# Buffers of a fused attention and recurrence layer placed by when they come free and at multiples of 128 bytes, three chunks of W_out read aside, one product moved ahead of its scan

## The chip, the core and the metric

The kernel runs on one core of one Trainium2 chip. The metric is the time of one execution in device microseconds. Five engines work side by side, each in its own order: TensorE (matmuls, PE in the views, its weight loads PEld), VectorE (DVE), ScalarE (ACT), GpSimd (POOL) and SyncE (SP, which here only issues DMAs). They meet at semaphores.

## The reference

A decoder layer on 2048 tokens of width 1024, all in float32:

```python
h = rmsnorm(x, ln_gain)
q, k, v, g_attn, x_lru, g_lru = split(h @ w_in)          # 1024, 256, 256, 1024, 1024, 1024 columns
y_attn = swa_sink_attention(rope(q), rope(k), v, sinks)  # 16 query heads of 64, 4 key heads, window 128
u = causal_depthwise_conv(x_lru, conv_w, conv_b)         # width 4
y_lru = rg_lru(u, ...)                                   # gates r, i; h_t = a_t h_(t-1) + sqrt(1-a_t^2) i_t u_t
y = concat([rmsnorm(y_attn * silu(g_attn)), rmsnorm(y_lru * silu(g_lru))])
out = rmsnorm(x + y @ w_out, final_gain)
```

## The kernel before

**Precision.** TensorE multiplies in the type fp32r. Each factor is split in a high part (written by ScalarE, rounded to fp32r) and a low part (the rest, written by VectorE), and a product is three matmuls: high x high, high x low, low x high.

**First phase** (`phase_a`). Four quarters of 512 tokens, each with four iterations, one per key head: 16 iterations `n`. An iteration projects nine groups of 128 columns of `w_in` (XL0, XL1, GL0, GA0, GA1, GL1, and KVG, Q0, Q1 for the next iteration), each as 8 blocks of the width x 3 matmuls of 512 columns (`project`, L1600) into one of four PSUM banks of `ring`. Between them TensorE makes the recurrent gates (`gates`, L1677), the scores of four blocks (`score`, L1639, two halves of the array at once, 256 columns), turns the probabilities (`turn_p`, L1650) and multiplies them by v (`weigh_v`, L1663). In the first quarter weights are split anew and stored; later they are loaded back. The recurrent channels of an iteration are two units, 0 and 1: `lru_scan(u)` (L1427) is the recurrence on VectorE, `gate_l(u)` (ScalarE, L953) the tanh of its gate, `silu_l(u)` (VectorE, L1395) the product that makes the silu of it and frees the gate's bank, `lru_gate(u)` the last product. A bank of the ring goes to the group four places on. In quarters 1 to 3 `silu_l(1)` counts three places at once (`ring_dve.three()`), and group Q0 needs the first of them: TensorE's Q0 waits for `silu_l(1)`. VectorE runs in that place, in every iteration but the last, `lru_scan(1)`, `silu_l(1)`, `lru_gate(1)`.

**Second phase** (`phase_b`): the output projection, 16 blocks of 128 tokens by 16 chunks `e` of 128 rows of `w_out`, six matmuls of 512 columns for each chunk and block (`multiply`, L223), in `STEPS` = 8 steps of two blocks. The chunks of `w_out` are made ready once, during the last iterations and the handover: SP loads a chunk into one of three slots of `w_raw` (`load_w`), ScalarE writes its high part (`high_w`, L164), VectorE its low part (`low_w`, L169), into `split` (chunks 0 to 7) and `wo_rest` (chunks 8 to 15). A slot comes free with the low part of the chunk three before. At the handover ScalarE waits for `ya_done`, `ya_out` and `yl_out`, the last iteration's y tiles stored in DRAM, raises `over`, and writes chunk 8, since `wo_rest` lies on tiles of the first phase, the y tiles among them; SP loads chunk 11 after `over`. In this handover VectorE also sums the squares of y (`sum_y`, L216) and TensorE adds them across partitions (L2051).

**Where tiles lie.** Tiles are placed one behind the other, each start rounded up to 32 bytes; the second phase's own tiles begin where the common ones end and lie over the first phase's. The program's first tile starts at byte 1152 of a partition, a multiple of 128. Its starts, modulo 128 bytes, of what TensorE reads, from the sizes in the code:

| tile | what it is to TensorE | start mod 128 |
|---|---|---|
| `ident` | moving operand of all transposes | 0 |
| `w_hi`, `w_lo`, `split` (h, later W_out), `y_own`, `wo_rest` | projections, moving and stationary | 96 |
| `k_hi`, `k_lo`, `q_hi`, `q_lo` | scores | 32 |
| `v_hl`, `dv_hl`, `p_hi`, `p_lo` and copies | probabilities by v; `p_hi`, `p_lo` the gates of unit 1 | 32 |
| `v_carry` | its zeros warm TensorE up at the start | 32 |
| `u_hi`, `u_lo`, `gw_hi`, `gw_lo` | gates of unit 0, gate weights | 64 |

What puts everything behind `ident` off a multiple of 128 are `ones` (4 bytes) and `egain` (64 bytes). All slices that TensorE takes of these tiles step by 512 or 2048 bytes, so a tile's start is that of all its slices; only `p_sb`, stationary in the transposes, has rows of 516 bytes.

Of the kernel before, what the change touches and what calls it, by code (L numbers as in the profile page):

```python
# [30 lines left out]
P = 128  # L31
# [96 lines left out]

class OutProjection:


    def __init__(self, nc, both, b, w_out, y_dram):
# [4 lines left out]
        self.y_lo = [both.y_own[:, 1, :, :], blocks(both.w_lo[:, 0:2, :])]  # L137
        self.first = both.split[:, :, :, :].rearrange("p q w (c d) -> p q w c d", c=4)
# [96 lines left out]
def hymba_kernel(nc, x, x_turned, ln_gain, w_tiles, sinks, w_gates, w_out, final_gain, channel_params, out_gains,  # L235
# [6 lines left out]
    with ExitStack() as top:  # L242
# [22 lines left out]
        both.y_own = sb("y_own", [P, 2, EC, P], F32R)  # L265

# [8 lines left out]
def phase_a(nc, top, block, both, signals_b, proj, x, x_turned, ln_gain, w_tiles, sinks, w_gates,  # L275
# [11 lines left out]
    with ExitStack() as ctx:  # L287
# [13 lines left out]

        xs = sb("x_stat", [P, 4])
# [3 lines left out]
        cosT, sinT, kraw, swp = (both.rope[:, i, :] for i in range(4))  # L306
        prev_mask = sb("prev_mask", [P, GQ, BLK], U8)
        cap = sb("cap", [P, 2, BLK])
        sink_all = sb("sink_all", [P, KV * GQ])
        sink_pairs = sink_all[:, :].rearrange("p (j s) -> p j s", s=2)  # L310
        prm = sb("prm", [P, NPRM, LRU_W // P])
# [4 lines left out]
        kc_ol = sb("kc_ol", [P, KV, BLK])  # L316
        k_carry, o_low = kc_ol[0:HD], kc_ol[HD:]
        vraw = sb("vraw", [P, 1 + NBLK, HD])
        v_hl = sb("v_hl", [P, 1 + NBLK, 2 * HD], F32R)
        dvraw = sb("dvraw", [P, NBLK, HD])  # L320
        dv_hl = sb("dv_hl", [P, NBLK, 2 * HD], F32R)
        v_carry = sb("v_carry", [P, KV, HD])
        qraw = sb("qraw", [P, T])
        qrot = sb("qrot", [P, T])
        q_hi = sb("q_hi", [P, 2, T], F32R)
        q_lo = sb("q_lo", [P, 2, T], F32R)

        s_sb = sb("s_sb", [P, 2, GQ, BLK + 1])
        p_sb = sb("p_sb", [P, 2, GQ, BLK + 1])
        smax = sb("smax", [P, 2, 4, GQ])  # L330
        sden = sb("sden", [P, 2, 2, GQ])
# [4 lines left out]
        o_sb = sb("o_sb", [P, 2, BLK])  # L336
        ya = sb("ya", [P, 2, T])
        xl = sb("xl", [P, CONV - 1 + T])
        cu = [sb(f"cu{u}", [P, T]) for u in range(UNITS)]
        u_hi = sb("u_hi", [P, T], F32R)  # L340
        u_lo = sb("u_lo", [P, T], F32R)
# [3 lines left out]
        ra = [sb(f"ra{u}", [P, T]) for u in range(UNITS)]  # L345
        a2 = sb("a2", [P, T])
        ri_all = sb("ri", [P, UNITS, T])
        ri = [ri_all[:, u, :] for u in range(UNITS)]
        gl = sb("gl", [P, T])
        hs = [sb(f"hs{u}", [P, T]) for u in range(UNITS)]  # L350
# [1830 lines left out]
```

## Time and profile before

| | us |
|---|---|
| median of 3 runs | 1372.2 (1370.55 to 1372.82) |
| the profiled execution | 1370.58 |
| its span in the profile | 1369.0 |
| iterations of the first quarter | 63.8 each |
| iterations of quarters 1 to 3 | 60.7 to 61.5 each |
| output projection after the handover | from about 1040 to the end |

The views tell the start of an instruction in us from the span's start and its duration. Matmuls overlap: a row of several goes from the first's start to the last's end, and what one costs in a stream is the time from start to start.

### The profile page before, as it was taken

The numbers are of one execution on the slowest core, as the hardware profiler recorded it, in microseconds if no ns is written. First come the engines' busy times: TensorE is split into PE (matmuls) and PEld (weight loads), VectorE is DVE, ScalarE is ACT, GpSimd is POOL, SyncE is SP. The second block draws the span as 40 slices with busy tenths as digits, with TensorE's granted clock in tenths as the row PEclk, the third lists the DMA queues.
The fourth block names the chain that finished last, engine by engine and source line by source line (L and its number), as shares of the span: only waits on it lengthen the run. The fifth ranks groups of instructions, "written<-read, shape, count | busy, mean of one in ns | idle before, by whom it ended". The sixth has DMA issues, their size and how long they took to land.

```text
span 1369.0 us, 22275 instructions
## 1 busy us (share of the span) xinstructions
PE 1348.3 (98%) x6692; PEld 1100.6 (80%) x6692; DVE 978.3 (71%) x1724; ACT 845.7 (62%) x1729; POOL 217.7 (16%) x247
## 2 busy tenths in 40 slices
PE   8999999999999999999999999999989999999998
PEld 7777777888888888788888888888877888888886
DVE  5998989969787877868787867868686444434442
ACT  7888797967777685867777585766764221322120
POOL 2020212122130312213030212213020000000000
PEclk9999999999999999999999999999999999999999
DMA  9766768675756676675757655454535423323220
GB/s 328 261 225 243 273 220 296 248 167 212 186 191 183 216 202 177 202 190 188 190 200 197 230 199 199 151 192 170 189 125 184 138 94 90 103 81 121 62 93 31
DMA packets 101746, 247.96 MB, mean 181 GB/s; under 512 B 9520, under 2 KB 45488, under 8 KB 101680
## 3 DMA queue, kind: packets, MB, share of 16 engines
q1 hardware_dynamic: 94656, 222.51, 50.5%
q0 software_dynamic: 7024, 24.65, 5.3%
q8 instruction: 31, 0.51, 0.1%
q14 instruction: 35, 0.29, 0.1%
HBM read 184.21 MB, written 62.92 MB: 181 GB/s over the span
## 4 chain that ended last, share of the span: by engine, by line
PE 71%; DVE 6%; ACT 5%; issue 3%; DMA 1%; ACTq 0%; DVEq 0%; POOL 0%; POOLq 0%
PE ring L1600 39%; PE acc_b L223 12%; PE ring L223 11%; PE ps_tv L1663 3%; PE ps_s L1639 2%; PE ring L1677 1%; DVE hs L1427 1%; PE ps_tv L1650 1%; ACT p_sb L910 1%; ACT ri L967 1%; DVE o_sb L1362 1%; DVE ri L1415 1%; PE ps_tv L1639 1%; ACT L991 1%; ACT ya L896 1%
## 5 line engine op out<-in xcount | busy, mean ns | idle before, releaser
L1600 PE MATMUL ring<-split,w_hi 128*128 128x512 f32 x2288 | 716.8, 394 | 3.0 <-DVE gl L1395 1.8
L1600 PEld LDWEIGHTS ring<-split,w_hi 128*128 128x128 f32 x2288 | 421.2, 188 | 100.7 <-issue 9.9
L1600 PE MATMUL ring<-split,w_lo 128*128 128x512 f32 x1144 | 446.1, 390 | 0.0
L1600 PEld LDWEIGHTS ring<-split,w_lo 128*128 128x128 f32 x1144 | 214.8, 188 | 45.8
L691 POOL TENSOR_SCALAR_AFFINE_SELECT p_hi_c<-p_hi 128x512 fp32r<-128x512 f32 x64 | 42.7, 667 | 502.9 <-ACT p_hi L918 502.9
L910 ACT ACTIVATE p_sb<-s_sb,smax 128x129 f32<-128x129 f32 x256 | 99.6, 391 | 0.6
L1893 ACT ACTIVATE w_hi<-res 128x1024 fp32r<-128x1024 f32 x15 | 15.9, 1060 | 132.3 <-DVE res L1966 132.3
L223 PE MATMUL acc_b<-wo_rest,y_own 128*128 128x512 f32 x384 | 90.3, 392 | 4.5 <-DVE rms L1951 3.6
L223 PE MATMUL ring<-split,y_own 128*128 128x512 f32 x384 | 91.6, 392 | 0.0
L1384 DVE SCALAR_TENSOR_TENSOR cu<-xl,prm,cu 128x512 f32<-128x512 f32 x96 | 72.2, 752 | 24.3 <-ACT cu L937 17.7
L223 PEld LDWEIGHTS acc_b<-wo_rest,y_own 128*128 128x128 f32 x384 | 72.1, 189 | 20.3 <-DVE rms L1951 3.7
L223 PEld LDWEIGHTS ring<-split,y_own 128*128 128x128 f32 x384 | 71.4, 188 | 14.7
L1966 DVE SCALAR_TENSOR_TENSOR res<-acc_b,rms,res 128x1024 f32<-128x1024 f32 x15 | 19.3, 1284 | 80.7 <-PE acc_b L223 80.6
L223 PE MATMUL ring<-split,w_hi 128*128 128x512 f32 x256 | 70.4, 397 | 0.0
L223 PE MATMUL acc_b<-wo_rest,w_hi 128*128 128x512 f32 x256 | 69.7, 389 | 0.0
L691 POOL TENSOR_SCALAR_AFFINE_SELECT p_lo_c<-p_lo 128x512 fp32r<-128x512 f32 x64 | 60.2, 941 | 50.4 <-DVE p_lo L1353 49.4
L1876 POOL DMA_DIRECT2D out_d<-res x15 | 8.0, 536 | 322.7 <-DVE res L1976 281.2
L1362 DVE TENSOR_TENSOR o_sb<-ps_tv,kc_ol 64x256 f32<-64x256 f32 x128 | 53.5, 418 | 5.2
L1324 DVE COPY_PREDICATED s_sb<-prev_mask,ps_s 128x512 f32<-128x512 uint8 x48 | 35.8, 745 | 29.5 <-ACT s_sb L902 28.7
L223 PEld LDWEIGHTS acc_b<-wo_rest,w_hi 128*128 128x128 f32 x256 | 48.1, 188 | 10.0
L223 PEld LDWEIGHTS ring<-split,w_hi 128*128 128x128 f32 x256 | 47.9, 190 | 9.9 <-issue 0.2
L923 ACT ACTIVATE kc_ol<-ps_tv 64x512 f32<-64x512 f32 x64 | 37.9, 593 | 28.5 <-PE ps_tv L1663 26.4
(253 smaller groups left out, 2414.4 us busy)
## 6 DMA issues: line engine op xcount, KB each, us to landing
w_hi<-w_split_scratch SPq DMA_DIRECT2D x108, 512.0 KB, 3.3
w_lo<-w_split_scratch SPq DMA_DIRECT2D x108, 512.0 KB, 4.8
w_raw<-w_tiles_d SPq DMA_DIRECT2D x36, 512.0 KB, 4.5
w_split_scratch<-w_hi SPq DMA_DIRECT2D x36, 512.0 KB, 5.1
w_split_scratch<-w_lo SPq DMA_DIRECT2D x36, 512.0 KB, 5.9
y_scratch<-hs POOLq DMA_DIRECT2D x32, 256.0 KB, 6.2
y_scratch<-ya POOLq DMA_DIRECT2D x16, 512.0 KB, 8.6
rows<-y_scratch SPq DMA_DIRECT2D x8, 1024.0 KB, 7.5
```

The costliest lines, as they stand in the source:

```text
L223: last = self.nc.tensor.matmul(banks[:, ACC[s, g][h], :], y[s][:, e, :], self.wo(e, low)[:, h * (D // 2):(h + 1) * (D // 2)], start=(e % ( ...
L691: nc.gpsimd.affine_select(out=dst[:, :, :], in_=f(src[:, :, :]), compare_op=ALU.is_ge, fill=0.0, base=0, pattern=[[0, GQ], [1, BLK]], chan ...
L910: nc.scalar.activation(p_sb[:, b % 2, h, :], s_sb[:, b % 2, h, :], ACT.Exp, bias=smax[:, b % 2, 0, h:h + 1], accum_out=sden[:, b % 2, 0, h ...
L923: nc.scalar.activation(o_low, ps_v[HD:, :, :], ACT.Copy).then_inc(*o_lowdone.one())
L1324: nc.vector.copy_predicated(s, prev_mask[:, :, :], scores_of(b)[:, :, 0:BLK]).then_inc(*s_sel.one())
L1362: nc.vector.tensor_tensor(o_sb[s * HD:(s + 1) * HD, :, :], pair(ps_v[0:HD], s), pair(o_low, s), ALU.add).then_inc(*o_sum.one())
L1384: stt(out=cu[u][:, :], in0=xl[:, tap:tap + T], scalar=prm[:, C_W0 + tap, bass.ds(G, 1)], in1=cu[u][:, :], op0=ALU.mult, op1=ALU.add).then_ ...
L1600: last = mm(bank(r), w[:, i % WSLOTS, k, :], h[:, par, k, :], start=(k == 0 and j == 0), stop=(k == KC - 1 and j == 2))
L1639: last = mm(scores_of(b)[:, 2 * half + j, :], v[rows, j, b * BLK:(b + 1) * BLK], k[rows, b * BLK:(b + 2) * BLK], start=(i == 0), stop=(i = ...
L1663: last = mm(ps_v[:, :, :], v[:, b, :], p[:, :, :], start=(i == 0), stop=(i == 3))
L1893: nc.scalar.activation(junk, res[:, s, :], ACT.Square, accum_out=stat[:, s, 0:1]).then_inc(*b.sq_done.one())
L1966: stt(out=r, in0=acc_of(s, g), scalar=rms[:, s, 2, g:g + 1], in1=r, op0=ALU.mult, op1=ALU.add).then_inc(*b.added.one())
```

## The change

Four things at once.

1. The order of the tiles in SBUF is new. `ones` grows to 128 bytes and stands with `egain` and `rms` (64 bytes each) behind the large common tiles; in the first phase what TensorE reads stands first, tiles that come free early ahead of those that come free late, and tiles of odd sizes behind. By the rule above, every tile of the table starts at a multiple of 128 afterwards.
2. `res` and `fgain` are placed first in the second phase, over `q_hi`, `q_lo`, `krot` and part of `k_hi`, and `wo_rest` behind them. Chunks 7, 8 and 9 of `w_out` are loaded into `res` and `fgain` instead of the slots, as soon as the last scores are made; blocks 0 and 1 of x and the final gain are loaded there after the low parts of chunks 7, 8 and 9.
3. The common gate `over` goes. ScalarE waits ahead of each high part for the first-phase tiles that it is written over; VectorE waits for `yl_out` ahead of the low part of chunk 15, SP for the y stores ahead of the second block's y load, which moves behind chunks 13 to 15.
4. In quarters 1 to 3, but for the last iteration, VectorE runs `silu_l(1)` ahead of `lru_scan(1)`; the first quarter keeps the order.

```diff
+ASIDE = (7, 8, 9)
+    def raw(self, e):
+        return self.aside[e] if e in ASIDE else self.both.w_raw[:, e % WSLOTS, :]
     def load_w(self, sp, e):
         if e >= WSLOTS:
-            sp.wait_ge(*self.b.wo_low.at(e - WSLOTS, 1))
-        sp.dma_start(self.both.w_raw[:, e % WSLOTS, :], self.w_out[0, e * P:(e + 1) * P, :]
+            sp.wait_ge(*self.b.wo_in[e % WSLOTS].at(e // WSLOTS - 1, 1))
+            if e not in ASIDE:
+                front = e - WSLOTS if e - WSLOTS not in ASIDE else e - 2 * WSLOTS
+                sp.wait_ge(*self.b.wo_low.at(front, 1))
+        sp.dma_start(self.raw(e), self.w_out[0, e * P:(e + 1) * P, :]
                      ).then_inc(*self.b.wo_in[e % WSLOTS].one())
...
         both.ident = sb("ident", [P, P])
-        both.ones = sb("ones", [P, 1])
-        both.egain = sb("egain", [P, EC])
         both.w_raw = sb("w_raw", [P, WSLOTS, D])
...
         both.y_own = sb("y_own", [P, 2, EC, P], F32R)
+        both.ones = sb("ones", [P, 2 * EC])[:, 0:1]
+        both.egain = sb("egain", [P, EC])
+        both.rms = sb("rms", [P, EC])[:, 0:12].rearrange("p (s i g) -> p s i g", s=2, i=3)
...
-                else:
+                elif q == 0:
                     lru_scan(1)
                     silu_l(1)
+                    lru_gate(1)
+                else:
+                    silu_l(1)
+                    lru_scan(1)
                     lru_gate(1)
...
-        proj.rest = sb("wo_rest", [P, EC // 2, 2, D], F32R)
+        rms = both.rms
         res = sb("res", [P, 2, D])
         fgain = sb("fgain", [P, D])
-        rms = sb("rms", [P, 2, 3, 2])
+        proj.rest = sb("wo_rest", [P, EC // 2, 2, D], F32R)
         stat = sb("stat", [P, 2, 4])
+        proj.aside.update(zip(ASIDE, (res[:, 0, :], res[:, 1, :], fgain[:, :])))
...
-            for e in range(7, 10):
+            sp.wait_ge(*a.scores.at(NITER, 0))
+            for e in ASIDE:
                 proj.load_w(sp, e)
-            proj.load_w(sp, 10)
-            sp.wait_ge(b.over, 1)
-            proj.load_w(sp, 11)
+            for e in range(10, 13):
+                proj.load_w(sp, e)
+            sp.wait_ge(*b.wo_low.at(7, 1))
             load_x(0, 0)
-            proj.load_w(sp, 12)
-            proj.load_y(sp, 1, 0)
             for e in range(13, EC):
                 proj.load_w(sp, e)
+            sp.wait_ge(*a.ya_out.at(NITER, 0))
+            for u in range(UNITS):
+                sp.wait_ge(*a.yl_out[u].at(NITER, 0))
+            proj.load_y(sp, 1, 0)
+            sp.wait_ge(*b.wo_low.at(8, 1))
             load_x(0, 1)
+            sp.wait_ge(*b.wo_low.at(9, 1))
...
-            act.wait_ge(*a.ya_done.at(NITER, 0))
-            act.wait_ge(*a.ya_out.at(NITER, 0))
-            for u in range(UNITS):
-                act.wait_ge(*a.yl_out[u].at(NITER, 0))
-            act.sem_inc(b.over, 1)
+            act.wait_ge(*a.scores.at(NITER, 0))
             proj.high_w(act, 8)
             proj.square_y(act, 0, 1, 0)
+            act.wait_ge(*a.one_minus.at(NITER, 0))
+            act.wait_ge(*a.ring_ready.at(NITER - 1, R_I1 + 1))
             proj.high_w(act, 9)
             proj.square_y(act, 0, 1, 1)
+            act.wait_ge(*a.i_x.at(NITER, 0))
             proj.high_w(act, 10)
+            act.wait_ge(*a.scanned.at(NITER, 0))
+            act.wait_ge(*a.yl_done.at(NITER, 0))
             proj.high_w(act, 11)
             root_y(0, 0)
-            for e in range(12, EC):
+            proj.high_w(act, 12)
+            act.wait_ge(*a.pv.at(NITER, 0))
+            act.wait_ge(*a.ya_done.at(NITER, 0))
+            for e in range(13, EC):
                 proj.high_w(act, e)
...
-            for e in range(13, EC):
+            for e in range(13, EC - 1):
                 proj.low_w(dve, e)
+            for u in range(UNITS):
+                dve.wait_ge(*a.yl_out[u].at(NITER, 0))
+            proj.low_w(dve, EC - 1)
```

`high_w` and `low_w` read `self.raw(e)` instead of the slot. The new order of the first phase's tiles is: `q_hi`, `q_lo`, `krot`, `k_hi`, `k_lo`, `qraw`, `qrot`, `a2`, `gw_raw`, `gw_hi`, `gw_lo`, `u_hi`, `u_lo`, `vraw`, `dvraw`, `v_carry`, `cu`, `ra`, `ri`, `gl`, `v_hl`, `dv_hl`, `p_hi`, `p_lo`, `p_hi_c`, `p_lo_c`, `p_sb`, `s_sb`, `xl`, `kc_ol`, the small ones, `hs`, `ya`.

## Rows read from the trace of the kernel before

**Rows 1.** The page's part 1: busy us, share of the span, instructions.
```profile
PE 1348.3 (98%) x6692; PEld 1100.6 (80%) x6692; DVE 978.3 (71%) x1724; ACT 845.7 (62%) x1729; POOL 217.7 (16%) x247
```
**Rows 2.** Windows: us, busy time by engine (instructions), granted clock, DMA share, GB/s.
```profile
94.71:158.51 63.80, 62.69 (x322) 50.43 (x321) 58.92 (x96) 53.29 (x107) 12.05 (x13) 1.00 0.70 250
406.21:467.39 61.18, 60.88 (x314) 49.51 (x313) 48.07 (x92) 44.48 (x98) 12.90 (x15) 1.00 0.63 192
1046.00:1346.00 300.00, 300.00 (x1350) 248.85 (x1348) 135.01 (x211) 77.45 (x100) 7.81 (x15) 1.00 0.29 91
```
**Rows 3.** Waits, whole span: who for whom: us, times, longest.
```profile
PEld ring L1600 <- DVE gl L1395: 3.2, 6, 0.5
```
**Rows 4.** Timeline of PE at the handover: start us, us; [idle before <-releaser].
```profile
1024.04 1.85 PE L223 MATMUL acc_b<-wo_rest,y_own 128*128 128x512 f32 x6 [3.61 <-DVE rms L1951]
...
1038.55 0.73 PE L223 MATMUL acc_b<-wo_rest,y_own 128*128 128x512 f32 x2 [0.94 <-DVE wo_rest L169]
```
**Rows 5.** Timeline of PE in the projection.
```profile
1106.85 11.04 PE L223 MATMUL acc_b<-wo_rest,y_own 128*128 128x512 f32 x48
1117.73 1.07 PE L223 MATMUL ring<-split,w_hi 128*128 128x512 f32 x4
```
**Rows 6.** Timeline of PE, score pairs; four pairs between these two left out.
```profile
113.07 0.28 PE L1639 MATMUL ps_tv<-k_hi,q_hi 64*128 64x256 f32 x2
...
113.67 0.28 PE L1639 MATMUL ps_tv<-k_hi,q_lo 64*128 64x256 f32 x2
```
**Rows 7.** Timeline of PE after its stall, and the window over it.
```profile
1025.68 1.91 PE L223 MATMUL ring<-split,w_hi 128*128 128x512 f32 x4
1027.38 1.06 PE L223 MATMUL ring<-split,w_lo 128*128 128x512 f32 x2
...
1025.40:1028.70 3.30, 3.30 (x10) 2.56 (x9) 3.20 (x6) 2.16 (x3) 0.00 (x0) 0.50 0.76 298
```
**Rows 8.** Timeline of PE in the prologue; by line: duration ns min/median/max.
```profile
7.54 0.38 PE L1576 MATMUL ps_tv<-ident,rows 128*128 128x128 f32 x2
7.75 0.61 PE L1567 MATMUL ps_tv<-v_carry 128*128 128x128 f32 x4
...
L1576 PE MATMUL ring<-ident,rows x4: 272/273/300, 6.9 to 7.2; 128*128 128x128 f32 x4
...
L1567 PE MATMUL ps_tv<-v_carry x36: 275/275/582, 1.3 to 11.8; 128*128 128x128 f32 x36
```
**Rows 9.** Timeline of ACT and of DVE around `silu_l(1)`, iteration 5.
```profile
389.44 0.57 ACT L953 ACTIVATE gl<-ring 128x512 f32<-128x512 f32 x1
...
390.75 1.27 DVE L1427 TENSOR_TENSOR_SCAN hs<-ra,h_carry,ri 128x512 f32<-128x512 f32 x1
...
392.14 0.69 DVE L1395 SCALAR_TENSOR_TENSOR gl<-gl,ring 128x512 f32<-128x512 f32 x1
```
**Rows 10.** Timeline of PE: transposes and the group behind them; iterations 5 and 12.
```profile
391.98 0.60 PE L1650 MATMUL ps_tv<-ident,p_sb 128*128 128x128 f32 x4
392.88 0.73 PE L1600 MATMUL ring<-split,w_hi 128*128 128x512 f32 x2 [0.30 <-DVE gl L1395]
...
399.38 0.60 PE L1650 MATMUL ps_tv<-ident,p_sb 128*128 128x128 f32 x4
399.74 0.71 PE L1600 MATMUL ring<-split,w_hi 128*128 128x512 f32 x2
...
819.14 0.60 PE L1650 MATMUL ps_tv<-ident,p_sb 128*128 128x128 f32 x4
819.77 0.70 PE L1600 MATMUL ring<-split,w_hi 128*128 128x512 f32 x2
```
**Rows 11.** Timeline of ACT and DVE at the handover: chunks 8 and 10.
```profile
1021.38 1.15 ACT L164 ACTIVATE wo_rest<-w_raw,egain 128x1024 fp32r<-128x1024 f32 x1 [3.35 <-POOLq L740]
...
1022.56 1.28 DVE L169 SCALAR_TENSOR_TENSOR wo_rest<-w_raw,egain,wo_rest 128x1024 fp32r<-128x1024 f32 x1 [3.97 <-ACT wo_rest L164]
...
1029.02 1.28 DVE L169 SCALAR_TENSOR_TENSOR wo_rest<-w_raw,egain,wo_rest 128x1024 fp32r<-128x1024 f32 x1
```

More of the change, by code:

```diff
@@ L137, in __init__ @@
         self.y_lo = [both.y_own[:, 1, :, :], blocks(both.w_lo[:, 0:2, :])]
+        self.aside = {}
         self.first = both.split[:, :, :, :].rearrange("p q w (c d) -> p q w c d", c=4)
@@ L299, in signal @@
             return s
-        xs = sb("x_stat", [P, 4])
-        rs_row = sb("rs_row", [P, P])
-        table_sink = sb("table_sink", [P, 1])
[L306 to L311, printed above, removed]
+        q_hi = sb("q_hi", [P, 2, T], F32R)
+        q_lo = sb("q_lo", [P, 2, T], F32R)
         krot = sb("krot", [HD, BLK + T])
@@ L314, in phase_a @@
         k_lo = sb("k_lo", [P, BLK + T], F32R)
[L316 to L322, printed above, removed]
         qraw = sb("qraw", [P, T])
         qrot = sb("qrot", [P, T])
[L325 to L331, printed above, removed]
+        a2 = sb("a2", [P, T])
+        gw_raw = sb("gw_raw", [P, UNITS, P])
+        gw_hi = sb("gw_hi", [P, UNITS, P], F32R)
+        gw_lo = sb("gw_lo", [P, UNITS, P], F32R)
+        u_hi = sb("u_hi", [P, T], F32R)
+        u_lo = sb("u_lo", [P, T], F32R)
+        vraw = sb("vraw", [P, 1 + NBLK, HD])
+        dvraw = sb("dvraw", [P, NBLK, HD])
+        v_carry = sb("v_carry", [P, KV, HD])
+        cu = [sb(f"cu{u}", [P, T]) for u in range(UNITS)]
+        ra = [sb(f"ra{u}", [P, T]) for u in range(UNITS)]
+        ri_all = sb("ri", [P, UNITS, T])
+        ri = [ri_all[:, u, :] for u in range(UNITS)]
+        gl = sb("gl", [P, T])
+        v_hl = sb("v_hl", [P, 1 + NBLK, 2 * HD], F32R)
+        dv_hl = sb("dv_hl", [P, NBLK, 2 * HD], F32R)
         p_hi = sb("p_hi", [P, GQ, BLK], F32R)
@@ L335, in phase_a @@
         p_lo_c = sb("p_lo_c", [P, GQ, BLK], F32R)
-        o_sb = sb("o_sb", [P, 2, BLK])
-        ya = sb("ya", [P, 2, T])
+        p_sb = sb("p_sb", [P, 2, GQ, BLK + 1])
+        s_sb = sb("s_sb", [P, 2, GQ, BLK + 1])
         xl = sb("xl", [P, CONV - 1 + T])
-        cu = [sb(f"cu{u}", [P, T]) for u in range(UNITS)]
-        u_hi = sb("u_hi", [P, T], F32R)
-        u_lo = sb("u_lo", [P, T], F32R)
         by_token = lambda w: w[:, :, :].rearrange("p h t -> p (h t)")
         u_parts = [(u_hi[:, :], u_lo[:, :]), (by_token(p_hi), by_token(p_lo))]
[L345 to L350, printed above, removed]
+        kc_ol = sb("kc_ol", [P, KV, BLK])
+        k_carry, o_low = kc_ol[0:HD], kc_ol[HD:]
+        prev_mask = sb("prev_mask", [P, GQ, BLK], U8)
+        cap = sb("cap", [P, 2, BLK])
+        smax = sb("smax", [P, 2, 4, GQ])
+        sden = sb("sden", [P, 2, 2, GQ])
         x_carry = sb("x_carry", [P, LRU_W // P, CONV - 1])
         h_carry = sb("h_carry", [P, LRU_W // P, 1])
-        gw_raw = sb("gw_raw", [P, UNITS, P])
-        gw_hi = sb("gw_hi", [P, UNITS, P], F32R)
-        gw_lo = sb("gw_lo", [P, UNITS, P], F32R)
+        xs = sb("x_stat", [P, 4])
+        rs_row = sb("rs_row", [P, P])
+        table_sink = sb("table_sink", [P, 1])
+        sink_all = sb("sink_all", [P, KV * GQ])
+        sink_pairs = sink_all[:, :].rearrange("p (j s) -> p j s", s=2)
+        o_sb = sb("o_sb", [P, 2, BLK])
+        prm = sb("prm", [P, NPRM, LRU_W // P])
+        hs = [sb(f"hs{u}", [P, T]) for u in range(UNITS)]
+        ya = sb("ya", [P, 2, T])
+        cosT, sinT, kraw, swp = (both.rope[:, i, :] for i in range(4))
         ring = both.ring
@@ L1762, in phase_a @@
         done.yl_out = yl_out
-        done.zeroed = zeroed
+        done.scores, done.pv, done.one_minus, done.i_x = scores, pv, one_minus, i_x
+        done.scanned, done.yl_done = scanned, yl_done
         return done
@@ L1805, in signals_of_phase_b @@
         sem("half_" + s) for s in ("product", "added", "sq", "mean", "root", "normed", "out"))
-    b.over, b.fgain_in, b.settled = sem("phase_a_over"), sem("fgain_in"), sem("settled_b")
+    b.fgain_in, b.settled = sem("fgain_in"), sem("settled_b")
     return b
```

4 lines of the change are left out of this document (2 added, 2 removed).

## The prediction, made before the changed kernel was run

> **What bounds the kernel now.** I read the page's busy line first: TensorE is busy 98% of the span [rows 1]. A busy share says nothing of the rate, and not where in the span the others come near, so next the stages. In an iteration of the first quarter VectorE is busy 58.92 of 63.80 us, almost as much as TensorE; in a later one 48.07 of 61.18; in the output projection 135 of 300 [rows 2]. So TensorE sets the pace, with VectorE close behind in the first quarter alone. TensorE hardly waits: the view of waits gives its weight loads 3.2 us in six waits for line 1395, `silu_l(1)` [rows 3], and the order of time one stall of 3.61 us where the projection begins [rows 4]. If a large gain is to be had, it is in the rate of the matmuls.
>
> The rate, start to start: 48 matmuls of 512 columns take 10.88 us, 226.7 ns each [rows 5]. [...]
>
> **The change, part by part.**
>
> *Starts at multiples of 128.* Nothing is added; every fp32r operand moves. [...] That saves 11.3 ns per stream. One iteration has 9 groups x 8 x 3 = 216 streams, 16 in `weigh_v`, 24 score pairs and 6 gate pairs, 262 in all: 2.96 us. What it is worth depends on who is next late.
> - Prologue: 72 streams, 0.8 us, half of it behind VectorE's low parts: 0.4.
> - First quarter, 4 iterations: VectorE's 58.92 us stay, so an iteration of 60.84 would ask 97% of it. Bounds 0 and 2.96 each; I take half, 1.5: 6.0.
> - Quarters 1 to 3, 11 iterations: VectorE goes from 79% to about 83%, so most of the 2.96 comes through; counted with the silu below.
> - Last iteration up to its handover to VectorE, some 40 us: 1.9.
> - Projection after 1038.55 us: 16 blocks x 16 chunks x 6 = 1536 streams, 23 chunk passes of 6 done by then, 1398 left: 15.8. VectorE and ScalarE are under half busy there, and cover nothing that would come out.
>
> [...]
>
> *Second silu ahead of its scan.* On VectorE the scan started at 390.75 and `silu_l(1)` at 392.14, to 392.83 [rows 9]; group Q0, whose bank waits for that silu in quarters 1 to 3, started at 392.88, 0.90 after the transposes ahead of it, where Q1 started 0.36 after its own [rows 10]: 0.54 lost, in six iterations [rows 3]. In the five others the pair of rows is 819.14 and 819.77, 0.63: 0.27 lost, that the view of waits does not list [rows 10]. Swapped, the silu starts 1.39 us earlier if its tanh is there: ScalarE's L953 ended at 390.01, 0.74 before the scan [rows 9]. The scan and its copy are then 0.7 later, in front of `lru_gate`, `gate_o(0)`, `add_o(1)`; the three together end where they ended, so `low_p(2)` and the softmax behind them don't move, and the POOL store only sees the same gate. Without the alignment this returns the wait: 6 x 0.54 + 5 x 0.27 = 4.6, 0.42 an iteration. With it, TensorE reaches Q0 about 1.2 us sooner (104 streams from GA0 to there), wants 1.62 and gets 1.39, so 0.23 stays: an iteration gives 2.96 + 0.42 - 0.23 = 3.15. I take off 0.3 for waits that a faster TensorE newly meets (a guess between 0 and the 1.1 it waits per iteration in the first quarter, 63.80 less 62.69 [rows 2]): 2.85 x 11 = 31.4.
>
> *Chunks 7 to 9 aside, and no common gate.* Before, ScalarE waited 3.35 us, from 1018.03 to 1021.38, because `over` needs all y stores landed [rows 11]. After it, VectorE runs low part 8 at 1022.56 to low part 10 at 1030.30 almost without idle time [rows 11], chunk 13 is loaded behind low part 10, and TensorE starts it at 1038.55 [rows 4]. Now ScalarE waits there for the last scores only, so its high part 8 moves up by that wait, and the line behind it to 1038.55 shifts as one: 3.3 gained. The clock's dip goes with the stall, but TensorE waits for VectorE again right after it, so it is not counted twice. Below that: nothing, if the transfers come late.
> The new waits. SP waits for the last scores before chunks 7 to 9, with 10 to 12 behind them; those need low parts 4 to 6, later anyway. SP waits for low part 7 before block 0 of x, with 13 to 15 behind, which need 10 to 12. The second block's y load now stands behind 13 to 15 and waits for the y stores; it is issued about two low parts later than before, but ScalarE, which reads it first, waits for the product that ends with chunk 15 anyway. VectorE waits for the recurrent stores before low part 15; ScalarE had seen them all landed at 1021.38 [rows 11], eight low parts before. ScalarE's other new waits name the last iteration's gates, scans and sums, on which the chunks of the projection that it serves at that point have been waiting anyway. The three early loads are 1.5 MB beside idle DMA time, ahead of nothing on SP. All of these I cost at nothing; were the y load late, it would show as one stall ahead of the second step, and cost no more than the 3.3 of this part.
>
> *Order of buffers else*: no instruction changes.
>
> **Sum.** 0.4 + 6.0 + 31.4 + 1.9 + 3.3 + 15.8 = 58.8 off the profiled execution's 1370.58 (span 1369.0 and 1.6 around it): 1311.8. The median of the three runs is 1.6 above that execution, so I forecast **1313**.
>
> **The rivals.**
> *The alignment does nothing* (a fixed cost per fp32r matmul). For: no row shows an aligned fp32r stream, and starts of 32, 64 and 96 cost alike. [...] Left: 4.6 + 3.3 = 7.9 off 1372.2, giving 1364; between 1361 and 1371 as the silu and the handover deliver.
> *The alignment works, but VectorE and ScalarE take over.* Iterations of the first quarter stay at 63.8, those after shrink by 1.2 us only; 0.4 + 13 + 3.3 + 15.8 = 32.5: about 1340. For: VectorE's 92% in the first quarter. Against: 79% after it, and silus ahead.
> *Slower: an aligned start costs more.* No row shows an fp32r stream that starts at a multiple of 128, so the sign is not certain. Price by the nearest rows: the one difference by start that the trace has is 112 against 107 ns, 5 ns a matmul [rows 8]; with the other sign on some 5700 streams it is +28, less the 7.9 above: 1392. It decides from 7.9/5700 = 1.4 ns per stream on, where it eats the other gains. Against: 32, 64 and 96 are alike, and the sign of the only such pair is the other one.
>
> **How the numbers follow.** Forecast 0.53, no effect of alignment 0.36, take-over 0.06, slower 0.05. The first case's own range is 1299 (213.3 ns a stream: 2.1 x 5700 = 12 more, and a little more in the first quarter) to 1328 (nothing of the first quarter comes through, and each later iteration loses 1.1 instead of 0.3: 6 + 9). It alone leaves out too much, so the range goes on into the first rival, to 1367, which leaves out its poorer third and the slower case: 1299 to 1367. About 0.2% (2.7 us) is what a measurement here can tell from no change. Faster: 0.53 + 0.06 + 0.26 of the 0.36 = 0.85; within: 0.08; slower: 0.05 + 0.02 = 0.07.
>
> **What would show it.** Alignment: 48 projection matmuls in 10.3 to 10.4 us instead of 10.88, score pairs at 108 to 110 ns; unchanged gaps prove the first rival at once. Silu: line 1395's wait gone from the L1600 view, silu before scan on VectorE. Handover: no wait on the POOL queue ahead of ScalarE's chunk 8, chunk 13 at least 3 us earlier after the last score. Take-over: gaps of 215 and yet iterations over 60 us, with VectorE or ScalarE ahead of TensorE in the waits. I am wrong if the gaps stay, or lie between.

## The result, and the profile after

| us | before | after |
|---|---|---|
| median of 4 runs | 1372.51 (1370.55 to 1372.84) | 1360.78 (1359.56 to 1361.32) |
| the profiled execution | 1370.58 | 1361.32 |
| its span | 1369.0 | 1359.7 |
| start of the first iteration | 30.83 | 31.16 |
| iterations 0 to 3 | 253.0 | 253.1 |
| iterations 4 to 14 | 670.75 | 665.78 |
| last iteration's start to the end | 414.4 | 409.7 |

The ratio is 0.9914, 95% interval 0.9899 to 0.9929: about 0.9% faster, 11.7 us by the medians. The forecast was 58.8 us off, to 1313. The four lower rows are from the starts of the 16 iterations in the two traces; what the spans lost, 9.3 us, is the 5.0 of iterations 4 to 14 and the 4.7 behind them, less 0.4 elsewhere. (The rest of the 11.7 is that the profiled execution of before was one of its faster ones, and that of after its slowest.)

Part 1 of the page of after (busy us, share of the span, instructions), beside [rows 1]:

```profile
PE 1343.9 (99%) x6692; PEld 1099.6 (81%) x6692; DVE 977.7 (72%) x1724; ACT 846.3 (62%) x1729; POOL 217.9 (16%) x247
```

The windows of after over an iteration of the first quarter, one of the second and a stretch of the output projection, beside [rows 2]:

```profile
95.01:158.85 63.84, 62.71 (x321) 50.42 (x320) 58.95 (x96) 53.30 (x107) 12.09 (x13) 1.00 0.70 250
405.33:465.91 60.58, 60.58 (x313) 49.46 (x312) 48.02 (x92) 44.63 (x98) 12.83 (x15) 1.00 0.64 194
1046.00:1346.00 300.00, 300.00 (x1350) 248.79 (x1349) 129.79 (x205) 72.71 (x95) 8.07 (x15) 1.00 0.29 93
```

In the first quarter nothing moved. An iteration of the second is 0.6 us shorter, and TensorE is busy in all of it. Its busy time fell as well, from 60.88 to 60.58, but the matmuls have not become faster: within the groups of the projections they start 227.7 ns apart in the mean of the trace, before 227.5. What is gone are the waits between groups. In the projection 1350 matmuls take 300 us, as many as before. The rate itself, on the timeline of PE in the projection of after, for 48 matmuls of 512 columns, beside [rows 5]:

```profile
1119.86 1.07 PE L236 MATMUL acc_b<-wo_rest,w_hi 128*128 128x512 f32 x4
...
1130.74 0.62 PE L236 MATMUL ring<-split,y_own 128*128 128x512 f32 x2
```

From start to start 10.88 us, to the hundredth what [rows 5] has: 226.7 ns each. Five score pairs take 0.59 us, before 0.60. So the alignment, the part that was to bring 51 of the 58.8 us (all but the 7.9 that the forecast gave to the other two) brought nothing.

The other two parts show. Second silu (line 1414 now, the scan 1446), on the timelines of DVE, ACT and PE of after, iteration 5, beside [rows 9, 10]:

```profile
390.53 0.68 DVE L1414 SCALAR_TENSOR_TENSOR gl<-gl,ring 128x512 f32<-128x512 f32 x1
391.12 1.27 DVE L1446 TENSOR_TENSOR_SCAN hs<-ra,h_carry,ri 128x512 f32<-128x512 f32 x1
```
```profile
389.18 0.58 ACT L972 ACTIVATE gl<-ring 128x512 f32<-128x512 f32 x1
```
```profile
391.71 0.60 PE L1674 MATMUL ps_tv<-ident,p_sb 128*128 128x128 f32 x4
392.06 0.70 PE L1624 MATMUL ring<-split,w_hi 128*128 128x512 f32 x2
```

The tanh ends 0.77 us ahead of the silu, the silu at 391.21, and group Q0 starts 0.35 us behind the start of the transposes, where it was 0.90 [rows 10]. Handover, on the timelines of PE and ACT of after (idle time before an instruction and its releaser in brackets), beside [rows 4, 11]:

```profile
1016.15 1.66 PE L236 MATMUL acc_b<-wo_rest,y_own 128*128 128x512 f32 x6 [0.32 <-DVE rms L1992]
...
1019.87 1.65 PE L236 MATMUL acc_b<-wo_rest,y_own 128*128 128x512 f32 x6 [0.68 <-DVE wo_rest L182]
...
1022.48 3.03 PE L236 MATMUL acc_b<-wo_rest,y_own 128*128 128x512 f32 x12 [0.59 <-DVE wo_rest L182]
...
1029.43 1.52 PE L236 MATMUL acc_b<-wo_rest,y_own 128*128 128x512 f32 x6
```
```profile
1013.36 1.14 ACT L177 ACTIVATE wo_rest<-res,egain 128x1024 fp32r<-128x1024 f32 x1
```

ScalarE writes chunk 8 with no wait ahead of it. TensorE's stall of 3.61 us is 0.32, two of 0.68 and 0.59 stand behind it, the granted clock is 1.00 from 1015 to 1030 us, and chunk 13 (at 1029.43) starts 79.44 us after the last iteration began, where it was 83.95.

### The profile page after: what moved, and what is told of

The parts are those of the page before. It is cut to its first block, busy times and chain, and to the rows that moved or that the text cites. A ratio compares the mean times of both kernels' runs of the same rounds, so it can differ in the third digit from the quotient of the medians.

```text
span 1359.7 us, 22292 instructions
## 1 busy us (share of the span) xinstructions
PE 1343.9 (99%) x6692; PEld 1099.6 (81%) x6692; DVE 977.7 (72%) x1724; ACT 846.3 (62%) x1729; POOL 217.9 (16%) x247
## 4 chain that ended last, share of the span: by engine, by line
PE 83%; DVE 4%; ACT 3%; issue 2%; DVEq 0%; ACTq 0%; POOL 0%; POOLq 0%
PE ring L1624 48%; PE acc_b L236 13%; PE ring L236 12%; PE ps_tv L1687 3%; PE ps_s L1663 2%; PE ps_tv L1674 2%; PE ring L1701 2%; PE ps_tv L1663 1%; ACT p_sb L929 1%; DVE hs L1446 1%; DVE w_lo L1132 1%; DVE o_sb L1381 0%; PE ring L1636 0%; PE acc_b L2096 0%; ACT ri L986 0%
```

## The experiments

Two questions: which part of the change gave what, and why the forecast's 11.3 ns per matmul did not come. Ratios are to runs of before on the same chip in the same session; each stream kernel ran once.

### One part at a time

The starts alone: the kernel before with a pad behind each tile of odd size (the same edit in each of the three places that define `sb`).

```diff
 def sb(name, shape, dt=F32):
-    return top.enter_context(nc.sbuf_tensor(name, shape, dt))
+    tile = top.enter_context(nc.sbuf_tensor(name, shape, dt))
+    over = -(-int(np.prod(shape[1:])) * (1 if dt == U8 else 4) // 32) * 32 % 128
+    if over:
+        top.enter_context(nc.sbuf_tensor(name + "_pad", [P, (128 - over) // 4], F32))
+    return tile
```

> The kernel before with one change: a pad behind each tile whose size is no multiple of 128 bytes, so that all that TensorE reads starts at one. Theory A (a fixed cost per matmul, the start does nothing): same time as before, 1370.5 to 1373, projection matmuls at 226.7 ns, iterations of quarters 1 to 3 at 60.7 and 61.2 us as before. Rival (placement brings something that the matmuls' spacing does not show, and the shorter iterations of the kernel after come from it): iterations at 60.5 and 60.6, about 1367. Forecast's own theory: 1320 or less.

Measured: 1370.38 against 1371.82, ratio 0.9992 (0.9983 to 1.0001): no difference that the measurement can tell. Its window over iteration 6 (counted from 0):

```profile
405.68:466.87 61.19, 60.91 (x313) 49.52 (x312) 48.03 (x92) 44.52 (x98) 12.89 (x15) 1.00 0.62 192
```

TensorE is busy 60.91 us of 61.19, before 60.88 of 61.18 [rows 2]. The starts, by themselves, bring nothing that shows here.

The silu alone: the kernel before with the order of two lines.

```diff
-                else:
+                elif q == 0:
                     lru_scan(1)
                     silu_l(1)
                     lru_gate(1)
+                else:
+                    silu_l(1)
+                    lru_scan(1)
+                    lru_gate(1)
```

> The kernel before with one change: in quarters 1 to 3 the second silu runs ahead of its scan. Theory A: all of what the iterations gained comes from here: eleven iterations of 60.5 and 60.6 us, 5.0 us off, 1367.5 by the median. Rival (half of it is the placement): iterations between, 1369 to 1371.

Measured: 1365.77 against 1371.82, ratio 0.9961 (0.9947 to 0.9975). The same iteration:

```profile
403.52:464.10 60.58, 60.58 (x314) 49.48 (x312) 48.04 (x92) 44.61 (x98) 12.82 (x15) 1.00 0.62 194
```

That is after's 60.58, with the tiles where they were before. Iterations 4 to 14 take 665.74 us, after's 665.78: all of that gain, 5.0 us, is the silu's. The median came out 1.7 below the 1367.5 expected; in the trace the first four iterations are 1.2 us shorter than before's, and their lengths scatter (below).

The handover alone: the kernel after, with the scan ahead of the silu again and 32 bytes behind `ident`.

```diff
+        shift = sb("shift", [P, 8])
         both.w_raw = sb("w_raw", [P, WSLOTS, D])
...
-                    silu_l(1)
                     lru_scan(1)
+                    silu_l(1)
```

> The kernel after with two parts undone: the scan ahead of the silu again, and all starts 32 bytes past a multiple of 128; left are the order of tiles, the chunks aside and the gate taken away. Theory: the handover is worth 4.7 us, from the last iteration's start to the end 409.7 instead of 414.4, and 1371.8 - 4.7 = 1367.1. Rival (the forecast's 3.3): 1368.5. Iterations of quarters 1 to 3 at 60.7 and 61.2 as before, either way.

Measured: 1364.82 against 1370.85, ratio 0.9951 (0.9937 to 0.9965). From the last iteration's start to the end 409.8 us; iterations at 60.8 and 61.2. By the trace it is 4.6 us, the theory's 4.7; the median moved by 6.0, with the first quarter's scatter in it (below). By the traces silu and handover, 5.0 and 4.6, add up to the 9.3 of the spans within 0.3.

The gate put back into the kernel after, chunks still aside:

```diff
+            act.wait_ge(*a.ya_done.at(NITER, 0))
+            act.wait_ge(*a.ya_out.at(NITER, 0))
+            for u in range(UNITS):
+                act.wait_ge(*a.yl_out[u].at(NITER, 0))
             act.wait_ge(*a.scores.at(NITER, 0))
             proj.high_w(act, 8)
```

> The kernel after with one change: ScalarE waits ahead of chunk 8 of W_out for the last iteration's y tiles to be stored, as the common gate did before; chunks 7 to 9 are still loaded aside. Theory: the gate's wait is what the handover lost; it comes back as a wait of about 3.4 us of ScalarE, TensorE stalls there for 3 to 4 us, drops to a granted clock of 0.50 for some matmuls, and the time is 1360.8 + 4.4 = 1365. Rival (the early load of the chunks carries half of the gain): 1362 to 1363.

Measured: 1363.61, ratio 0.9943 (0.9929 to 0.9956), 2.8 over after's median; from the last iteration's start to the end 413.5 us, 3.8 more than after. The theory had 1365, the rival 1362 to 1363: the median lies between them, and the trace nearer the theory. Its PE and ACT at the handover:

```profile
1018.33 2.18 PE L236 MATMUL acc_b<-wo_rest,y_own 128*128 128x512 f32 x6 [3.98 <-DVE rms L1996]
1020.31 1.91 PE L236 MATMUL ring<-split,w_hi 128*128 128x512 f32 x4
```
```profile
1015.68 1.15 ACT L177 ACTIVATE wo_rest<-res,egain 128x1024 fp32r<-128x1024 f32 x1 [3.75 <-POOLq L759]
```

ScalarE's wait is back at 3.75 us, TensorE's stall at 3.98, and behind it four matmuls need 1.71 us to the next row's start (1022.02), 427 ns each at a granted clock of 0.50, as in [rows 7]. So of the handover's 4.7 us the gate is 3.8. The 0.9 left is the size of the wait at chunk 13 in the kernel before [rows 4], which is gone in this kernel too. By the code chunk 13 is loaded behind low part 10 before and after; what differs is the time from there to its high part. The load in the chain of before that ended last, and ScalarE's chunk 13 in after (its slot was freed at 1022.42, the end of low part 10):

```profile
1030.33 5.68 DMA w_raw<-w_out_d
```
```profile
1025.81 1.15 ACT L177 ACTIVATE wo_rest<-w_raw,egain 128x1024 fp32r<-128x1024 f32 x1 [1.46 <-DMA w_raw<-w_out_d]
```

That is 5.7 us before and 3.4 after. Before, the loads of chunk 12 and of the next y were issued just ahead of it, at 1027.72 and 1028.24; now chunk 12 is loaded long before and y behind chunk 15. Which of the two shortened it, and what the gate's going alone would bring with the loads in their old order, was not tried.

All parts but the starts: the kernel after, every operand but `ident` 32 bytes past a multiple of 128.

```diff
+        shift = sb("shift", [P, 8])
         both.w_raw = sb("w_raw", [P, WSLOTS, D])
```

> The kernel after with one change: a tile of 32 bytes behind ident, so that every other tile that TensorE reads starts 32 bytes past a multiple of 128; order of tiles, chunks aside, gate and silu as in the kernel after. Theory A (the start is nothing): 1360 to 1361.5, iterations at 60.44 and 60.57 us against 60.47 and 60.58. Rival (the aligned starts give what the padded kernel before hinted at, 1.4 us): 1362 to 1362.5. Forecast's own theory: over 1400.

Measured: 1360.81, ratio 0.9921 (0.9907 to 0.9935), after's time. The same iteration, as short as after's:

```profile
402.96:463.52 60.56, 60.56 (x314) 49.48 (x313) 48.03 (x92) 44.64 (x98) 12.88 (x15) 1.00 0.64 194
```

### What a matmul's rate hangs on

Matmuls by themselves, each form in a loop of its own. Its lines are told apart by form:

```python
L60  mm(bank[:, 0, :], wt[:, 0:P], mv[:, 0:512])            # start 0; L62 to L68: 4, 16, 32, 64 bytes on
L72  mm(bank[:, 1, 0:384], wt[:, 0:P], mv[:, 0:384])        # L74 256 columns, L76 128
L78  mm(bank[0:64, 4, :], wt[:, 0:64], mv[:, 0:512])        # L80 a stationary of 32 columns
L84  mm(bank[:, 7, :], wb[:, 0:P], mb[:, 0:512])            # bf16
L97  mm(bank[:, 2, 0:256], wt[:, 0:P], mv[:, 0:256])        # after idle time
```

> A kernel that holds nothing but streams of 48 matmuls each, with its output left zero: the whole computation is left out. It measures the start-to-start time of fp32r matmuls by the moving start (0, 4, 16, 32 and 64 bytes past a multiple of 128), the columns (512, 384, 256, 128), the stationary's start, width (128, 64, 32 columns) and rows (128, 64), with bf16 beside them, and, after idle time, at the lower granted clock. [...]

The timeline of PE in this kernel (start, us, form, count); then the stretch after idle time in two windows, 196 to 197 and 196 to 199 us:

```profile
76.78 8.50 PE L72 MATMUL bank<-mv,wt 128*128 128x384 f32 x48
85.12 5.91 PE L74 MATMUL bank<-mv,wt 128*128 128x256 f32 x48
90.87 5.47 PE L76 MATMUL bank<-mv,wt 128*128 128x128 f32 x48
96.18 11.21 PE L78 MATMUL bank<-mv,wt 128*64 128x512 f32 x48
...
129.54 10.53 PE L84 MATMUL bank<-mb,wb 128*128 128x512 bf16 x48
139.92 5.40 PE L86 MATMUL bank<-mb,wb 128*128 128x256 bf16 x48
```
```profile
195.46 1.86 PE L97 MATMUL bank<-mv,wt 128*128 128x256 f32 x7 [13.17 <-ACT raw L53]
...
195.46 3.78 PE L97 MATMUL bank<-mv,wt 128*128 128x256 f32 x16 [13.17 <-ACT raw L53]
```

All these start at multiples of 128, both operands. 384 columns take (85.12 - 76.78)/48 = 173.8 ns; 256 take 119.8; 512 took 226.7 in the second half of L60. That is 106.9 for the 256 columns from 256 to 512, which leaves 12.9 ns beyond what goes by columns, aligned as they are: the forecast's view, that a start off a multiple of 128 costs them, is out. bf16 takes 216.2 for 512 columns and 109.2 for 256 in the mean of the trace, some 2 beyond. At a granted clock of 0.50, nine matmuls of 256 columns take 1.92 us, 213.3 ns each, and 512 took (1027.38 - 1025.68)/4 = 425 [rows 7]: nothing beyond there, within the rounding. Streams at other starts took 229 to 237 ns, which no row of before has; a narrow stationary 230 to 232, not less, so the 12.9 do not go by the stationary's columns.

The second stream kernel puts a stream at start 0 between any two others.

```python
L61, L65, L73, L79, L83, L87  mm(bank[:, ...], wt[:, 0:P], mv[:, 0:512])
L63  mv[:, 8:520]                            # moving 32 bytes on
L71  wt[:, 8:P + 8], mv[:, 0:512]            # stationary 32 bytes on
L75  wt[:, 8:P + 8], mv[:, 8:520]            # both 32
L77  wt[:, 24:P + 24], mv[:, 24:536]         # both 96
L81  mv[:, 0:1024:2]                         # every second element
L85  mv[:, 0:1].broadcast_to([P, 512])       # one element 512 times
```

> Streams of 48 matmuls again, output left zero, the whole computation left out. Between streams at start 0 stand streams with the moving operand 4, 32 and 96 bytes past a multiple of 128, the stationary 32 past, both 32 past, both 96 past (as in the kernel before), the moving operand with every second element, and with one element read 512 times; last, fp32r in turn with bf16. The first stream kernel had 226.7 ns at start 0 and 229 to 237 at other starts, but also 230 to 232 at start 0 with a narrow stationary, so the starts' part is open. Theory A1 (the start is nothing, a stream holds the phase that it fell into): streams at start 0 differ among themselves as much as from the others. Theory A2 (other starts cost 2 to 10 ns): every stream at start 0 at 226.7, the others at 229 to 237. [...]

```profile
42.61 11.05 PE L61 MATMUL bank<-mv,wt 128*128 128x512 f32 x48
53.50 11.37 PE L63 MATMUL bank<-mv,wt 128*128 128x512 f32 x48
64.71 11.08 PE L65 MATMUL bank<-mv,wt 128*128 128x512 f32 x48
...
97.76 11.36 PE L71 MATMUL bank<-mv,wt 128*128 128x512 f32 x48
108.96 11.05 PE L73 MATMUL bank<-mv,wt 128*128 128x512 f32 x48
119.85 11.07 PE L75 MATMUL bank<-mv,wt 128*128 128x512 f32 x48
130.75 11.09 PE L77 MATMUL bank<-mv,wt 128*128 128x512 f32 x48
141.69 11.08 PE L79 MATMUL bank<-mv,wt 128*128 128x512 f32 x48
152.61 21.91 PE L81 MATMUL bank<-mv,wt 128*128 128x512 f32 x48
174.34 11.08 PE L83 MATMUL bank<-mv,wt 128*128 128x512 f32 x48
185.26 10.65 PE L85 MATMUL bank<-mv,wt 128*128 128x512 f32 x48
195.75 11.09 PE L87 MATMUL bank<-mv,wt 128*128 128x512 f32 x48
```

Start to start, over 48: 226.9 ns with both at 0 (L61), 233.5 with the moving operand 32 bytes on (L63), 233.3 with the stationary 32 bytes on (L71), and 227.1 and 227.9 with both 32 or both 96 on (L75, L77). Neither A1 nor A2: for this form, what counts is how far apart the two operands start. The kernel before had that distance at zero already: its table of starts has 96 and 96 for the projections, 32 and 32 for scores and probabilities. After has it at zero too.

On the 12.9 ns: every second element takes 453 ns, twice 226.7; one element read 512 times takes 218.5, 8 ns less than 226.7. So the time changes with how the moving operand is read; what the 12.9 are, this does not tell. In turn with bf16 a pair took 460 ns, more than the 442.9 of the two alone (226.7 and 216.2), with starts 421 and 39 ns apart; which of the two the rest belongs to was not shown.

The third steps the distance from 0 to 128 bytes.

```python
L57 mv[:, 0:512]   L59 mv[:, 1:513]   L61 mv[:, 2:514]   ...   L93 mv[:, 31:543]   L95 mv[:, 32:544]
L97  wt[:, 0:1].broadcast_to([P, P])         # stationary of one column; L99 both operands
L103 mv[:, 0:128].unsqueeze(1).broadcast_to([P, 4, 128])
```

> Streams of 32 fp32r matmuls, output left zero, the whole computation left out. The second stream kernel had 226.7 ns where the moving and the stationary operand start alike modulo 128 bytes (both 0, both 32, both 96) and 233 to 237 where they do not. This one steps the moving start from 0 to 128 bytes past the stationary's in steps of 4 to 8 bytes; then come a stationary of one column read 128 times, both operands of one column, a stationary of every second column, 128 moving columns read four times, and two streams with a stationary of 64 columns, starts equal and 64 bytes apart. Theory D (the distance between the two starts modulo 128 counts, and equal starts are the best case): 226.7 at 0 and 128 bytes, 228 to 238 between, nowhere under 226. [...]

```profile
17.43 7.42 PE L57 MATMUL bank<-mv,wt 128*128 128x512 f32 x32
24.69 7.73 PE L59 MATMUL bank<-mv,wt 128*128 128x512 f32 x32
32.26 7.62 PE L61 MATMUL bank<-mv,wt 128*128 128x512 f32 x32
...
158.80 7.63 PE L95 MATMUL bank<-mv,wt 128*128 128x512 f32 x32
166.27 7.58 PE L97 MATMUL bank<-mv,wt 128*128 128x512 f32 x32
```

226.9 ns at 0 (7.26 over 32), 236.6 at 4 bytes, between 229 (12 and 64 bytes) and 240 (120 bytes) at the 17 others, and 233.4 at 128, where 226.7 was expected. No distance is better than zero, and "modulo 128" is out. A stationary of one column took 231.9 ns, 128 moving columns read four times 226.9: neither is faster.

The fourth goes on in steps of 128 bytes: L57 to L69 are 0, 128, 256, 384, 512, 768 and 1024; L93 and L95 are bf16 at 32 and 128.

> Streams of 32 fp32r matmuls, output left zero, the whole computation left out. The moving start goes in steps of 128 bytes up to 1024 past the stationary's; then the stationary itself starts 128 and 256 bytes on, and the moving operand at, before and behind it; then 256 columns at distances of 0, 32, 128 and 256 bytes, and bf16 at 0, 32, 128 and 256. Theory E (the distance counts modulo 256): 226.7 ns at 0, 256, 512, 1024 and 233.4 at 128, 384, wherever the stationary starts. Rival (modulo 512): 233.4 at 256 too; against it, the output projection's second half ran at 226.7 with operands 256 bytes apart modulo 512. 256 columns: 120 at 0 and 256, more at 32 and 128. [...]

```profile
16.52 7.42 PE L57 MATMUL bank<-mv,wt 128*128 128x512 f32 x32
23.77 7.62 PE L59 MATMUL bank<-mv,wt 128*128 128x512 f32 x32
31.23 7.43 PE L61 MATMUL bank<-mv,wt 128*128 128x512 f32 x32
38.50 7.62 PE L63 MATMUL bank<-mv,wt 128*128 128x512 f32 x32
45.96 7.43 PE L65 MATMUL bank<-mv,wt 128*128 128x512 f32 x32
...
133.88 7.07 PE L93 MATMUL bank<-mb,wb 128*128 128x512 bf16 x32
140.79 7.07 PE L95 MATMUL bank<-mb,wb 128*128 128x512 bf16 x32
```

Start to start over 32: 226.6, 233.1, 227.2, 233.1 ns at 0, 128, 256, 384, and 226.6 to 227.2 at 512, 768 and 1024. The period is 256 bytes, and with the stationary itself 128 or 256 bytes on it was the distance again that decided: 226.9 to 228.1 at 0 and 256 apart, 232.5 and 233.1 at 128. bf16 stays at 216 at the four distances tried. Other forms do not follow: 256 columns take 119.7 at 0, 117.8 at 32, 119.1 at 128; a stationary of 64 columns took 230 at 0 and 228 at 64 in the sweep above. Nor do the kernel's gates of unit 0 (two halves of 64 rows at once): from the second pair to the third the trace of before has 224 ns, where the operands start 128 bytes apart modulo 256 (worked out from the tile sizes), and that of after 235, at zero.

In the kernel: the same tiles as after, w and h of the projections 32 bytes apart; and then 128 bytes apart, where every start is still a multiple of 128.

```diff
         both.w_lo = sb("w_lo", [P, WSLOTS, D], F32R)
+        shift = sb("shift", [P, 8])          # the second kernel: [P, 32]
         both.rows = sb("rows", [P, 2, D])
```

> The kernel after with one change: 32 bytes between w_lo and the tiles behind it, so that w_hi and w_lo start at a multiple of 128 and all else that TensorE reads 32 bytes past one. In the projections the stationary (w) and the moving operand (h) then start apart modulo 128 bytes, and in the output projection every second block's do. Theory D (the distance of the two starts counts): the projections' streams go from 226.7 to about 233 ns: 216 of 6.5 ns are 1.4 us an iteration, 62.0 instead of 60.6, and 768 streams of the output projection 5 us: 1360.8 + 21 + 1 + 5 = 1388. Rival (the distance counts only where one stationary is used again and again, as in the stream kernels): 1360.8 and no change of the iterations.

> The kernel after with one change: 128 bytes between w_lo and the tiles behind it. Every operand still starts at a multiple of 128 bytes, but in the projections the two start 128 bytes apart modulo 256. Theory E: as with 32 bytes apart, streams at 233 to 234 ns, iterations of quarters 1 to 3 at 61.7 us, 1380. Rival (a multiple of 128 is enough in the kernel, where the stationary changes from matmul to matmul): 1360.8.

Measured: 1380.02, ratio 1.0063 (1.0048 to 1.0078), and 1378.33, ratio 1.0046 (1.0029 to 1.0063). The windows of the first over an iteration of the first and of the second quarter; then the second's over one of the second:

```profile
94.99:158.59 63.60, 63.33 (x321) 50.35 (x320) 58.37 (x96) 53.30 (x107) 12.28 (x13) 1.00 0.70 251
...
408.42:470.19 61.77, 61.77 (x314) 49.44 (x313) 48.07 (x92) 44.57 (x98) 12.71 (x15) 1.00 0.62 190
```
```profile
409.11:470.75 61.64, 61.64 (x314) 49.59 (x313) 48.03 (x92) 44.54 (x98) 12.72 (x15) 1.00 0.64 190
```

1.2 and 1.1 us more than after's 60.58: in the trace the projections' matmuls are 5.5 and 4.9 ns further apart in the mean (233.2 and 232.6 against 227.7, 3200 of them). Theory E holds in the kernel. The 1388 expected was 8 too high: 1.2 an iteration and not 1.4, and nothing in the first three iterations. There the iteration is 63.60 us, with TensorE busy 0.6 us more than in after (62.71), and is no longer than there.

### In the first quarter

The silu ahead of its scan there too (the kernel after, without the branch for `q == 0`):

> The kernel after with one change: the first quarter too has the second silu ahead of its scan. In the first quarter the Q0 group waits for its weights' low part (0.2 to 0.4 us an iteration), and the silu frees one place that no group needs so soon. Theory: no change, 1360 to 1361.5, first iterations at 63.3 to 63.9 us. Rival (it is late there too): 0.3 to 0.6 us off each of four iterations, 1358.5 to 1359.5.

Measured: 1358.64, ratio 0.9909 (0.9895 to 0.9923). That is the rival's time, but the rival is not shown: its iterations 1 and 2 take 63.26 us each, after's 63.84 and 63.80, yet kernels with the first quarter unchanged have such iterations too (63.36 in the one with the handover only, 63.38 and 63.33 with the gate put back). Beside the 1360.81 of the shifted kernel in the same session it is the fastest here, though the two intervals overlap.

Unit 1's first tap ahead of unit 0's low part, as well:

```diff
                 low_gates()
+                if q == 0:
+                    conv(1, (0,))
                 low_u(0)
...
-                conv(1)
+                conv(1, (1, 2) if q == 0 else (0, 1, 2))
```

> The kernel after with two changes in the first quarter: the second silu ahead of its scan there too (which alone gave 1358.6), and the first tap of unit 1's convolution ahead of unit 0's low part, in a place where VectorE waits 0.44 us for ScalarE. TensorE's wait for unit 1's low part (0.5 to 1.0 us in each of the first three iterations) is to shrink by 0.4: 1358.6 - 1.2 = 1357.4. Rival (ScalarE, which writes the high part between, is late then): 1358.6.

Measured: 1363.35, ratio 0.9942 (0.9929 to 0.9956): worse by 4.7 than with the silu alone, where 1.2 was to be gained. By the traces the first four iterations take 255.4 us, there 251.1. The tap on its DVE:

```profile
111.36 0.75 DVE L1404 SCALAR_TENSOR_TENSOR cu<-xl,prm,cu 128x512 f32<-128x512 f32 x1 [1.80 <-ACT cu L956]
```

It waits 1.80 us for ScalarE's product, and the low parts that TensorE needs wait behind it. In the old place the same tap found its input there.

## Why the prediction was wrong, point by point

**Starts at multiples of 128** (51 of the 58.8 us, 0.53 of the chance): the step that failed is the price per stream, 215.4 ns, 11.3 less than before. It was the author's estimate. No run shows those 11.3 ns, which 0.4, 6.0, 1.9, 15.8 and most of the 31.4 in the sum rest on, nor the 213.3 at the lower end of the range: measured were 226.7, in after, in the padded kernel and in the stream kernels at start 0. The rows of before have two lengths: 226.7 ns for 512 columns and 120 for 256 [rows 5, 6] are 106.7 for 256 columns more, so 213.3 for 512 and 13.3 beyond, the time of 32 columns or 128 bytes. The author took the 13.3 for a 17th block of 128 bytes, which a stream would touch that starts off a multiple of 128. That reading fitted both lengths, and the 425 ns at a granted clock of 0.50 [rows 7] are twice 213.3 within the rounding; a cost that the start does not touch, the first rival, fitted the two lengths as well, and that is what the rows show. What tipped it were 107 against 112 ns [rows 8], 0.38 - 0.273 us against (0.61 - 0.275)/3, between operations that differ in more than the start. The 107 is a rounding besides: in the trace these transposes start 109 ns apart, as the four of [rows 10] have it, (0.60 - 0.273)/3. So the two were 3 ns apart, not 5. The score pairs, too, lie 118.2 ns apart in the mean of the trace and not 120, which would make it 9.7 beyond and not 13.3. In the stream kernel 128 fp32r columns at start 0 take (96.18 - 90.87)/48 = 110.6: near the 112, aligned. What the 12.9 ns of the stream kernel are is not settled: 119.8, 173.8 and 226.7 ns for 256, 384 and 512 columns of fp32r have them, 213.3 and 425 for 256 and 512 at a granted clock of 0.50 do not, and one element read throughout takes 8 ns less.

**The first rival**, with 0.36, is what happened: the gaps stayed. It gave 1364, from 1361 to 1371; the median is 1360.78, just under: both other parts gave more than their price, 9.7 us in the traces instead of 7.9, and the medians lie 11.7 apart where the traced spans lie 9.3 apart. That starts of 32, 64 and 96 cost alike holds within some 4%: in the trace of before 512 columns lie 228 to 233 ns apart in `weigh_v` (32), 224 in the gates of unit 0 (64), 226.7 in the projection (96).

**Second silu**: right. 4.6 forecast, 5.0 measured over the eleven iterations, and 5.0 when done alone; tanh there in time, Q0 0.35 behind the transposes, iterations 60.5 and 60.6. That the scan's users would lose nothing held too, as far as TensorE goes: in iteration 6, the window shown above, it is busy without a break.

**Handover**: the mechanism was right, the term mis-sized: 3.3 forecast, 4.7 measured. The wait of ScalarE alone was counted. But eight matmuls at a granted clock of 0.50, 425 ns each and so 0.2 us longer [rows 7], went with the stall; the prediction left them out, as TensorE waits for VectorE right behind (0.94 us at chunk 13, [rows 4]). That wait went as well, with the shorter load of chunk 13. Stalls and slow matmuls of before are 3.61 + 0.94 + 1.6 = 6.2 us, of after 0.32 + 0.68 + 0.59 = 1.6: 4.6 between them. The new waits on SP, VectorE and ScalarE, costed at nothing, cost TensorE nothing that shows: behind 1022.48 it waits for no chunk.

**First quarter** (6.0 of the sum): it would most likely have failed even with faster matmuls, which no run here has. With streams 5.5 ns slower its first three iterations stayed at 63.5 to 63.6 us, so their length hardly hangs on TensorE's rate. Only the fourth followed, from 61.56 to 62.70.

**Quarters 1 to 3**: the forecast that what a stream gains or loses comes through there was right, in the direction that could be tried: 5.5 ns on 216 streams are 1.19 us, and 1.2 showed.

**The slower rival** (an aligned start costs more) did not come, but its kind exists: 32 or 128 bytes between the operands, 18 to 19 us. The change kept clear of it, since it moved the operands of each matmul to the same place modulo 256 (worked out from the tile sizes: 128 for all), which its rule does not demand. That was luck.

**The range**, 1299 to 1367, holds the time because it was drawn on into the first rival, not by the forecast's mechanism. With two readings that fit alike, 0.53 for the one worth seven times the other was too much.

## What to carry to other kernels

A rate that two mechanisms explain equally is worth one stream kernel with both operands moved, not a hint from rows of other operations. For fp32r matmuls of 512 columns with a stationary of 128 by 128, let the two operands start at the same place modulo 256 bytes (226.6 to 228.1 ns here, 229 to 240 at other distances): a multiple of 128 for each is neither needed nor enough. When a gate goes, add up all that stands in its shadow (stall, lower clock behind it, next wait; here 3.61, 1.6 and 0.94 us), and for a step that frees a bank look who waits for it before the steps that nobody waits for.

## What the runs showed of the hardware that was not expected

- The distance between the starts of stationary (128 by 128) and moving operand moves a 512-column fp32r matmul between 226.7 ns (zero) and 229 to 240 (all others tried up to 128 bytes, the worst at 120). In steps of 128 bytes it repeats every 256: 226.6 to 227.2 at 0, 256, 512, 768 and 1024, 233.1 at 128 and 384. bf16 stays at 216. Shorter and narrower matmuls do not follow it (256 columns 117.8 to 119.7, a stationary of 64 columns 230 at zero and 228 at 64).
- fp32r matmuls of 256, 384 and 512 columns take 119.8, 173.8 and 226.7 ns, 106.9 for the last 256 columns and so 12.9 beyond what goes by columns; at a granted clock of 0.50 256 take 213.3 and 512 take 425, with nothing beyond. bf16 takes 109.2 and 216 ns for 256 and 512, some 2 beyond.
- A moving operand of every second element takes twice the time, 453 ns; one element read throughout 218.5.
- The iterations of the first quarter come in lengths of 63.3 and 63.8 us in one and the same kernel (the padded kernel has 63.68, 63.36 and 63.83). Between the traces of after and of the shifted kernel, 2.4 us apart, 1.4 stand in the first four iterations and 1.0 ahead of them. What sets which was not tried.
